# A one-core decoder trunk: first and last microseconds re-sequenced, output turned to token rows on chip

**Trace summary.** One profiled execution on the slowest core, in us unless ns is written; L12 is line 12 of the kernel. 1 busy time (PEld: TensorE's weight loads), 2 busy tenths in 40 slices (PEclk: granted clock), 3 DMA queues, 4 the chain that ended last, 5 costly groups with the idle time before them and its releaser, 6 DMA issues.

```text
span 1297.3 us, 26115 instructions
## 1 busy us (share of the span) xinstructions
PE 1275.5 (98%) x10282; PEld 1270.3 (98%) x10282; DVE 881.3 (68%) x1098; ACT 684.4 (53%) x894; POOL 49.4 (4%) x47
## 2 busy tenths in 40 slices
PE   6999999999999999999999999999999999999996
PEld 6999999999999999999999999999999999999996
DVE  7666555877775786665566665568788777766654
ACT  5444445757766554444454444457578565544531
POOL 1000001000000010000010000010000001000000
PEclk9999999999999999999999999999999999999998
DMA  7555555544334555555545555545543444655551
GB/s 273 190 171 175 177 172 172 178 163 147 131 129 134 174 168 179 179 176 178 179 163 182 175 178 178 178 165 179 172 137 131 147 160 165 208 183 193 172 193 59
DMA packets 61217, 219.30 MB, mean 169 GB/s; under 512 B 6992, under 2 KB 8144, under 8 KB 61008
## 3 DMA queue, kind: packets, MB, share of 16 engines
q1 hardware_dynamic: 60704, 217.53, 50.3%
q10 hardware_dynamic: 432, 0.59, 0.1%
HBM read 217.04 MB, written 1.05 MB: 168 GB/s over the span
## 4 chain that ended last, share of the span: by engine, by line
PE 97%; DVE 1%; ACT 1%; DMA 0%; issue 0%; DVEq 0%; ACTq 0%
PE bank L984 31%; PE bank L983 31%; PE bank L985 31%; PE bank L1105 1%; PE bank L1196 1%; PE bank L1225 1%; PE bank L1094 1%; DVE w_lo L611 0%; PE bank L1077 0%; DMA gain<-gains 0%; DVE xg L619 0%; PE bank L1112 0%; PE bank L997 0%; PE bank L1237 0%; PE bank L1095 0%; ACT xh L396 0%
## 5 line engine op out<-in xcount | busy, mean ns | idle before, releaser
L611 DVE TENSOR_TENSOR w_lo<-raw,w_hi 128x1024 fp32r<-128x1024 f32 x408 | 511.1, 1259 | 258.5 <-ACT w_hi L390 252.6
L983 PE MATMUL bank<-xh,w_hi 128*128 128x272 f32 (+1 forms) x2240 | 644.1, 288 | 11.9 <-DVE xl L625 11.4
L984 PE MATMUL bank<-xl,w_hi 128*128 128x272 f32 (+1 forms) x2240 | 642.2, 287 | 0.0
L985 PE MATMUL bank<-xh,w_lo 128*128 128x272 f32 (+1 forms) x2240 | 640.3, 286 | 0.0
L390 ACT ACTIVATE w_hi<-raw 128x1024 fp32r<-128x1024 f32 x408 | 428.7, 1057 | 398.4 <-PE bank L985 393.2
L983 PEld LDWEIGHTS bank<-xh,w_hi 128*128 128x128 f32 x2240 | 423.3, 189 | 12.9 <-DVE xl L625 10.3
L984 PEld LDWEIGHTS bank<-xl,w_hi 128*128 128x128 f32 x2240 | 421.7, 188 | 0.2
L985 PEld LDWEIGHTS bank<-xh,w_lo 128*128 128x128 f32 x2240 | 421.8, 188 | 0.0
L983 PE MATMUL bank<-gh,w_hi 128*128 128x272 f32 (+1 forms) x1024 | 292.9, 286 | 0.0
L984 PE MATMUL bank<-gl,w_hi 128*128 128x272 f32 (+1 forms) x1024 | 292.1, 285 | 0.0
L985 PE MATMUL bank<-gh,w_lo 128*128 128x272 f32 (+1 forms) x1024 | 291.9, 285 | 0.0
(11 more groups left out here) (170 smaller groups left out, 700.7 us busy)
## 6 DMA issues: line engine op xcount, KB each, us to landing
raw<-stream SPq DMA_DIRECT2D x408, 512.0 KB, 3.3
table<-tables SPq DMA_DIRECT2D x1, 1424.0 KB, 8.0
out<-h SPq DMA_DIRECT2D x4, 256.0 KB, 2.4
h<-tokens ACTq DMA_DIRECT2D x2, 272.0 KB, 5.8
h<-tokens SPq DMA_DIRECT2D x2, 272.0 KB, 5.8
rv_gb<-squares SPq DMA_DIRECT2D x1, 384.0 KB, 8.4
square<-squares SPq DMA_DIRECT2D x1, 128.0 KB, 7.9
gain<-gains ACTq DMA_DIRECT2D x1, 28.0 KB, 5.2
```

Source lines behind the costliest of these rows:

```text
L611: eng.tensor_tensor(w_lo[:, slot, :], raw[:, slot, :], w_hi[:, slot, :].bitcast(F32), ALU.subtract).then_inc(lo_ready, 1)
L983: pe.matmul(out, wh, hi, start=first, stop=False)
L984: pe.matmul(out, wh, lo, start=False, stop=False)
L985: mm = pe.matmul(out, wl, hi, start=False, stop=last)
```

**Timings so far.**

| | before |
|---|---|
| time, median of 3 | 1299.32 us (1299.04 to 1299.36) |
| profiled execution | 1299.08 us, span 1297.3 us |
| TensorE busy | 1275.5 us (98%) |
| VectorE / ScalarE / GpSimd busy | 881.3 / 684.4 / 49.4 us |
| chain that ended last, by engine | TensorE 97%, VectorE 1%, ScalarE 1% |
| TensorE's longest idle time | "PE bank L983 <- DVE xl L625": 11.4 us in 3 waits |

**Reference program.**

```python
def rmsnorm(x, g):
    r = lax.rsqrt(jnp.mean(xf * xf, axis=-1, keepdims=True) + EPS)
    return (xf * r) * g
def swiglu(x, w_gu, w_down):
    a, b = jnp.split(x @ w_gu, 2, axis=-1)
    return (jax.nn.silu(a) * b) @ w_down
def reference(...):              # 16 meta tokens + 256 tokens, D_MODEL 1024, D_FF 2816, all float32
    for l in range(DEPTH):       # DEPTH 2
        h = h + 0.5 * swiglu(rmsnorm(h, ffn1_norm[l]), ffn1_w_gu[l], ffn1_w_down[l])
        h = h + mixer(rmsnorm(h, mix_norm[l]), ...)     # retention + stick-breaking attention
        h = h + 0.5 * swiglu(rmsnorm(h, ffn2_norm[l]), ffn2_w_gu[l], ffn2_w_down[l])
    return rmsnorm(h, final_norm)[:, CHUNK:]             # the 256 real tokens
```

**Modification.** Start: the gains and `h` are one array; the first piece comes in two halves; `xh` is made by ScalarE from `h` with the gain as its scale and `xl` by VectorE in one operation per chunk, without `xg`; three matmuls on zeros run ahead; the first two pieces are multiplied in passes (`first_pieces`), hi hi ahead of those that need `w_lo` and `xl`; the squares of the first round come behind the splits of pieces 0 to 2, the last two pairs in `xg`, and their sum on TensorE moves from the fourth piece to the sixth. In the other rounds TensorE's first unit waits by chunk, not by pair. End: the last piece is ordered by output chunk, with 8 transposes of finished chunks between its halves; the last pair is handled by chunk; GpSimd adds up squares; the sum of squares comes out with tokens on partitions (128x2), so root and reciprocal are on 128x2; the 8 chunks are transposed on TensorE, scaled on the way out by VectorE and ScalarE, and stored as rows of tokens by two queues. The loop over layers is unrolled in Python (it ran once and the second layer stood behind it already).

```diff
 NEG = -2.0 ** 100
+GAINS = (3 * DEPTH + 1) * DC
+HALF = PIECE // 2
+WARM = 3
...
         w_lo = sb("w_lo", [P, RING, PIECE], F32R)
-        h = sb("h", [P, DC, T])
+        gain_h = sb("gain_h", [P, GAINS + DC * T])
...
         rn = xg[:, 1, 0, :]
+        hg = rg[:, :, 0:SEQ]
+        out_tok = rv[:, :, :]
...
+        def squares_home(rnd, p):
+
+            return sqh[:, :, :] if rnd or p == 1 else xg[:, p - 2, :, :]
...
+                c0, c1 = GAINS + 2 * p * T, GAINS + 2 * (p + 1) * T
+                sp_.dma_start(gain_h[:, c0:c1], h_in[:, c0:c1]).then_inc(h_loaded[p], 16)
+
+            sp_.dma_start(raw[:, 0, 0:HALF], stream[0, :, 0:HALF]).then_inc(raw_first, 16)
+            sp_.dma_start(raw[:, 0, HALF:], stream[0, :, HALF:]).then_inc(raw_ready[0], 16)
             load(1, 1)
+            load_h(2)
             load_h(3)
             load(2, 2)
             load(3, 3)
...
+            sp_.wait_ge(out_ready, 1)
+            sp_.dma_start(h_out[0:P, 0:4 * P], out_tok[:, 0, 0:4 * P]).then_inc(out_stored, 16)
+            sp_.wait_ge(out_ready, 2)
+            sp_.dma_start(h_out[P:2 * P, 0:4 * P], out_tok[:, 1, 0:4 * P]).then_inc(out_stored, 16)
+            sp_.wait_ge(out_stored, 16 * 4)
...
+                pool.tensor_tensor(ssq[:, :, :], ssq[:, :, :], squares_home(rnd, p), ALU.add).then_inc(ssq_added, 1)
...
+            add_squares(3 * DEPTH, 1)
+            n = 3 * DEPTH * ADDS
+            for i, part in enumerate((ssq[:, 1, :], sqh[:, 0, :], sqh[:, 1, :])):
+                pool.wait_ge(ssq_added, n + i + 1)
+                if i == 1:
+                    pool.wait_ge(sq_ready, 3 * DEPTH * PAIRS + PAIRS - 1)
+                pool.tensor_tensor(ssq[:, 0, N_META:T], ssq[:, 0, N_META:T], part[:, N_META:T], ALU.add).then_inc(ssq_added, 1)
...
+                for c in (2 * p, 2 * p + 1):
+                    eng.activation(xh[:, c, q0:T], h[:, c, q0:T], ACT.Copy, scale=gain[:, rnd, c:c + 1]).then_inc(xh_ready, 1)
...
+                    if p > 1 and rnd:
                         eng.wait_ge(ssq_added, rnd * ADDS + (p - 1))
-                    eng.activation(sqh[:, :, q0:T], h[:, c:c + 2, q0:T], ACT.Square).then_inc(sq_ready, 1)
+                    eng.activation(squares_home(rnd, p)[:, :, q0:T], h[:, c:c + 2, q0:T], ACT.Square).then_inc(sq_ready, 1)
...
+                if not final or p < PAIRS - 1:
+                    squares_of_h(rnd, p, q0)
+                    return
+                for c in (DC - 2, DC - 1):
+                    eng.wait_ge(h_new, rnd * PAIRS + (c - DC + 2))
+                    eng.activation(last_squares[:, c - DC + 2, q0:T], h[:, c, q0:T], ACT.Square).then_inc(last_sq, 1)
...
+            for p in range(2):
+                c0, c1 = (GAINS + 2 * p * T if p else 0), GAINS + 2 * (p + 1) * T
+                eng.dma_start(gain_h[:, c0:c1], h_in[:, c0:c1]).then_inc(h_loaded[p], 16)
...
+            eng.wait_ge(raw_first, 16)
+            eng.activation(w_hi[:, 0, 0:HALF], raw[:, 0, 0:HALF], ACT.Copy).then_inc(hi_first, 1)
+            eng.wait_ge(h_loaded[0], 16)
+            hi_of_h(0, 0, 0)
+            eng.wait_ge(raw_ready[0], 16)
+            eng.activation(w_hi[:, 0, HALF:], raw[:, 0, HALF:], ACT.Copy).then_inc(hi_ready, 1)
+            eng.wait_ge(h_loaded[1], 16)
+            hi_of_h(0, 1, 0)
+            split_hi(1, 1, first=True)
+            eng.wait_ge(h_loaded[2], 16)
+            hi_of_h(0, 2, 0)
+            eng.wait_ge(h_loaded[3], 16)
+            hi_of_h(0, 3, 0)
+            split_hi(2, 2, first=True)
+            squares_of_h(0, 0, 0)
+            squares_of_h(0, 1, 0)
+            split_hi(3, 3, first=True)
+            squares_of_h(0, 2, 0)
+            squares_of_h(0, 3, 0)
...
+            eng.wait_ge(tok_ms, 1)
+            eng.activation(r[:, 0:2], ms[:, 0:2], ACT.Sqrt).then_inc(tok_rms, 1)
+            for i in range(2):
+                eng.wait_ge(tok_r, 1)
+                eng.wait_ge(turned, 3 + i)
+                eng.activation(out_tok[:, i, 4 * P:], bank[:, 2 * i + 1, :], ACT.Copy, scale=ms[:, i:i + 1]).then_inc(out_halves, 1)
+                eng.wait_ge(out_halves, i + 1)
+                eng.dma_start(h_out[i * P:(i + 1) * P, 4 * P:], out_tok[:, i, 4 * P:]).then_inc(out_stored, 16)
...
+            def lo_of_chunk(rnd, c, q0, done):
+
+                eng.wait_ge(xh_ready, rnd * DC + (c + 1))
+                eng.scalar_tensor_tensor(xl[:, c, q0:T], h[:, c, q0:T], gain[:, rnd, c:c + 1], xh[:, c, q0:T].bitcast(F32),
+                                         ALU.mult, ALU.subtract).then_inc(done, 1)
...
+                lo_of_chunk(rnd, 2 * p, q0, x_half)
+                lo_of_chunk(rnd, 2 * p + 1, q0, x_ready)
...
+                    eng.wait_ge(h_new, (rnd - 1) * PAIRS + (p + 1))
+                    gain_of(rnd, c)
+                    gain_of(rnd, c + 1)
                 else:
-                    eng.wait_ge(h_new, (rnd - 1) * PAIRS + (p + 1))
-                    scale_h(rnd, p, q0)
                     lo_of_h(rnd, p, q0)
+
+            def gain_of(rnd, c):
+
+                eng.tensor_scalar(hg[:, c, :], h[:, c, N_META:T], gain[:, rnd, c:c + 1], None, ALU.mult).then_inc(gained, 1)
+
+            def last_pair(rnd, n):
+
+                for i, c in enumerate((DC - 2, DC - 1)):
+                    if i == 0:
+                        eng.wait_ge(last_half, 1)
+                    else:
+                        eng.wait_ge(piece_done, n + 1)
+                    eng.scalar_tensor_tensor(h[:, c, N_META:T], bank[:, 6 + i, N_META:T], 0.5, h[:, c, N_META:T],
+                                             ALU.mult, ALU.add).then_inc(h_new, 1)
+                    eng.wait_ge(h_new, (rnd - 1) * PAIRS + (PAIRS + i))
+                    gain_of(rnd, c)
...
+            eng.wait_ge(hi_first, 1)
+            eng.tensor_tensor(w_lo[:, 0, 0:HALF], raw[:, 0, 0:HALF], w_hi[:, 0, 0:HALF].bitcast(F32),
+                              ALU.subtract).then_inc(lo_first, 1)
+            eng.wait_ge(h_loaded[0], 16)
+            lo_of_chunk(0, 0, 0, x_half)
+            lo_of_chunk(0, 1, 0, x_ready)
+            eng.wait_ge(hi_ready, 1)
+            eng.tensor_tensor(w_lo[:, 0, HALF:], raw[:, 0, HALF:], w_hi[:, 0, HALF:].bitcast(F32),
+                              ALU.subtract).then_inc(lo_ready, 1)
+            eng.wait_ge(h_loaded[1], 16)
+            lo_of_h(0, 1, 0)
+            split_lo(1, 1)
+            eng.wait_ge(h_loaded[2], 16)
+            lo_of_h(0, 2, 0)
+            eng.wait_ge(h_loaded[3], 16)
+            lo_of_h(0, 3, 0)
             split_lo(2, 2)
             split_lo(3, 3)
...
+            eng.wait_ge(sums_done, 1)
+            eng.tensor_scalar(ms[:, 0:2], bank[:, 4, 0:2], 1.0 / DC, EPS, ALU.mult, ALU.add).then_inc(tok_ms, 1)
+            eng.wait_ge(tok_rms, 1)
+            eng.reciprocal(ms[:, 0:2], r[:, 0:2]).then_inc(tok_r, 1)
+            for i in range(2):
+                eng.wait_ge(tok_r, 1)
+                eng.wait_ge(turned, 1 + i)
+                eng.tensor_scalar(out_tok[:, i, 0:4 * P], bank[:, 2 * i, :], ms[:, i:i + 1], None, ALU.mult).then_inc(out_ready, 1)
...
+            pe.wait_ge(g_ready, 1)
+            for i in range(WARM):
+                pe.matmul(bank[:, 7, 0:T], gv[:, 0, 0:P], gv[:, 0, :], start=True, stop=True)
+
+            def in_passes(n, blocks, turns, waits):
+
+                for part, bs, wait in waits:
+                    wait()
+                    for b in bs:
+                        hi, lo, out, first, last = blocks[b]
+                        wh, wl = w_hi[:, n, b * P:(b + 1) * P], w_lo[:, n, b * P:(b + 1) * P]
+                        if part == "hi hi":
...
+                def third_hi():
+                    pe.wait_ge(hi_ready, 2)
+                    x_hi(2)
+
+                low, high = range(4), range(4, BLOCKS)
+                in_passes(0, k_half(xh, xl, 0, b, 0), None,
+                          [("hi hi", low, first_hi), ("lo hi", low, lambda: pe.wait_ge(lo_first, 1)), ("hi lo", low, lambda: x_lo(0)),
+                           ("hi hi", high, second_hi), ("lo hi", high, lambda: pe.wait_ge(lo_ready, 1)), ("hi lo", high, lambda: x_lo(1))])
+                in_passes(1, k_half(xh, xl, 1, b, 0), None,
+                          [("hi hi", low, third_hi), ("hi hi", high, lambda: x_hi(3)),
+                           ("lo hi", range(BLOCKS), lambda: pe.wait_ge(lo_ready, 2)),
+                           ("hi lo", low, lambda: x_lo(2)), ("hi lo", high, lambda: x_lo(3))])
...
-                wait_x(0)
-                piece(0, {0: lambda: wait_x(1) if early else None, 4: lambda: wait_x(1)})
-                piece(1, {0: lambda: wait_x(2), 4: lambda: wait_x(3)})
+                wait_half(0)
+                piece(0, {0: lambda: wait_x(1) if early else None, 2: lambda: wait_x(0), 4: lambda: wait_half(1), 6: lambda: wait_x(1)})
+                piece(1, {0: lambda: wait_half(2), 2: lambda: wait_x(2), 4: lambda: wait_half(3), 6: lambda: wait_x(3)})
...
```

(160 more changed lines are left out.)

8 lines of the change are left out of this document (removed).

**Forecast.** The prediction took TensorE, busy 98% of the span, to bound the kernel. From 1299.3 us it took 6.6 at the start and 4.0 at the end, giving 1288.8 us, range 1286.5 to 1291.5.

**After the run.** About level: a run takes 0.48% less time than it did.

The changed kernel takes 1292.70 us (median of 5, 1291.88 to 1293.88) against 1299.32 (median of 5, 1299.04 to 1299.36): ratio 0.9952, 95% interval 0.9941 to 0.9963, 6.6 us faster. The forecast was 1288.8 with a range that ended at 1286.5 and 1291.5. The profiled execution is the one of 1293.88 us, the longest of the five. What moves this kernel's time from run to run is the subject of experiments 3 and 4.

What follows compares the result with a forecast made beforehand.

Steps and rivals of the forecast that it cites:

- only the two ends count: Whole kernel: TensorE's waits, 11.4 us, all fall in the first 20 us; finer splitting at five inner boundaries brings nothing.
- The start: Kernel's beginning: TensorE starts at 6.3 us, third piece at 13.2 to 14.7 instead of 20.54; saves 6 to 7.3 us.
- what comes next: Start, after TensorE begins: ScalarE's half split 0.5, two chunks 0.7, split 1.06, four chunks 1.4, split 1.06 us.
- the last split: Start, after ScalarE's work and ahead of the third piece: VectorE's split, 1.25 us.
- 18 of them: Start of the kernel before: 18 matmuls at 0.227 us in a 4.1 us window; later pace 0.125 us each.
- The end: Last product to span's end: 12.0 us becomes about 8.0, as the reciprocal and most of the scaling go; saves 4 us.
- the eight transposes: End, inside the last piece: eight transposes take 1.1 us.
- The last sums: End, after update and square of one chunk and before the factor: sums take 0.3 us.
- the two scalings: End, before the last write: two scalings of 0.65 us each.
- The rival: Five inner boundaries: finer waits and smaller ScalarE operations starve TensorE, 3 us each, about 1303 us; chance of slower 0.02.

Runs made afterwards that it cites:

- experiments 3 and 4: The changed kernel with five matmuls on zeros in place of three: 1291.94 us; the changed kernel with none: 1293.37 us.

**Why the prediction was wrong.**

The main cause of the measured outcome: both ends gained about what was forecast, 10 us together, and a side effect on addresses took 3.7 us back. With 32 bytes of padding that put TensorE's operands back on multiples of 128 bytes, and nothing of the kernel's work changed, the changed kernel took 1288.9 us, against the forecast of 1288.8; as it was written it took 1292.7. That 1288.9 lies so near the forecast is partly luck, as the start below shows.

- The failed step: "only the two ends count". The prediction took the pace of TensorE between them as given, because the five inner boundaries showed no wait. They still show none. The pace itself was the term put at nothing. The diff joins the gains and `h` in one array, which moves the tiles behind it by 224 bytes, and TensorE's products from `xh`, `xl`, `gh` and `gl` became slower: 2.996 to 3.011 us a piece in a down stage (the second matmul of a swiglu, from `gh` and `gl`), 2.807 to 2.833 in the last gate and up stage (the first, from `xh` and `xl`). The third to the last piece took 1261.7 us before and 1265.5 after. The kernel before with the same shift by padding alone took 1302.7 against 1299.0 us; with only `h`, `xh` and `xl` moved, the stages that read `xh` and `xl` slowed and the down stages did not. The term was missing from the sum: 3.7 us.
- The start was forecast to save 6 to 7.3 us, with the third piece at 13.2 to 14.7 us. It was at 15.24 in the profiled execution of the changed kernel, its slowest of five (5.3 saved), and at 13.96 with the padding (6.6 saved). The size came out near, the working only in part. The prediction named ScalarE as what comes next and added up its work and the last split; those terms make 12.3 us, not 13.2, and the split was indeed ready at 12.72. But TensorE was the limit: from 6.43 us to the third piece it ran 48 products without a wait. What moves the third piece is when TensorE leaves the pace of 0.227 us a product: near 12.5 us, after 26 slow products, and near 9.5, after 13, in these two. The prediction had 18 of them in the kernel before and said that the time hangs on how long TensorE stays slow, but its range left out the late case. The changed kernel's median is 1.2 us below that profiled execution; if all of this lies at the start, the saving on the median was about 6.5 us (an estimate).
- The end was forecast to save 4.0 us and saved 3.7: 12.0 us from the last product to the span's end became 7.5, and the eight transposes inside the last piece cost 0.8 (1.1 was estimated). The last sums took 0.6 us (0.3 was estimated). ScalarE's second scaling started at 1288.05, 1.2 us after the first, because it issued its store in between; I had counted the two scalings back to back.
- The rival, that finer waits would let TensorE run dry at the inner boundaries, did not happen: with the addresses put back, the third to the last piece took 1262.0 us against 1261.7 in the kernel before. The 0.2 us between them is one short wait near 32 us, in the first stage.
- The sum was written as 1299.3 - 6.6 - 4.0 = 1288.8; it is 1288.7.

On the pace at the start: 272 columns in 0.227 us are 1.2 a nanosecond, the lower of the clock's two levels; the granted clock of the profile's windows reads 1.00 there, so in the first microseconds it is read from the products, not from that column. TensorE had been idle from 4.6 to 6.4 us behind three matmuls on zeros, all at the slow pace. With five of them the pace rose before the last was done (4.18 us for five, 3.09 for three), and after 0.8 us of idle time every product ran at the full pace. The Trainium skill, "TensorE: Matmul & The Clock Gate", Part 1, says that the engine starts throttled, that activity releases it, and that under unbroken matmuls the moment varies from run to run by about half a microsecond. Here, with 1.8 us of idle time behind three matmuls on zeros, it was near 12.5 us as the kernel was written and near 9.5 with the padding, 3 us apart; with no matmuls ahead it was near 11.3.

**What to carry to other kernels.**

When a change adds, joins or removes an array, look where the tiles behind it now begin: here 224 bytes of small constants cost 3.7 us of 1299 in matmuls that nobody touched, and 32 bytes of padding gave them back. Measure the offsets rather than trust one: none was best in every stage here. Compare the pace of a stage that the change doesn't touch, by counting products between two points, before explaining a shortfall by the stages that it does. A busy TensorE with no waits can still be slower.

**What the hardware showed that was not expected.**

- The pace of TensorE's 128x128 products in fp32r depends on where the rows of the streamed operand begin. In the gate and up stages of 272 columns a piece of 24 products took 3.000 us with tiles that begin 0 or 64 bytes past a multiple of 128, and 3.007 with tiles 96 past one; with 256 columns it took 2.807 and 2.833. In the down stages of 272 columns 0, 64 and 96 gave 2.996, 3.001 and 3.011. Within a tile the rows of the next chunk begin 64 bytes further in that count, so 96 stands for 96 and 32 in turn. The sign is not the same everywhere: 20 pieces of the last down stage, of 256 columns, took 56.73, 56.53 and 56.80 us at 0, 64 and 96, and the 20 pieces of the second mixer that read `gh` and `gl` took 58.79 us at 0 and 58.59 at 96. Why is not shown, and offsets that are not multiples of 32 were not tried. The Trainium skill, "SBUF — State Buffer", in the specifications, gives cache lines of 16 bytes for SBUF. All these offsets are multiples of 16, so by that figure alone none should differ; the measurement decides, and here they differ by up to 0.9%.
- The changed kernel's spread of 2.0 us over five runs (before: 0.3) goes with the moment at which TensorE's pace doubles: with five matmuls on zeros in place of three the spread was 0.11 us over four runs. Most of it is not of the addresses: with the padding and three it was still 1.3.
